# Gated linear attention in a hybrid decoder step: four output tiles, decay logits as row tiles behind the first projection piece, state updates as row tiles of 32

## The chip, the core and the metric

The kernel runs on one core of one Trainium2 chip. The metric is the device time of one execution in microseconds (us), lower is better; the numbers given are medians over executions. One execution was also recorded by the hardware profiler, and its trace gives the durations used below.

## The reference, cut to what matters

The reference is one inference step of a one-layer decoder over a prompt (1024 tokens and 16 meta tokens) and a sample group (8 sequences of 8 new tokens), 1104 tokens in all. The layer has two branches from one input projection, sparse attention and gated linear attention (GLA); both are projected, gated, merged and followed by a feed-forward block. The change lies in the stage that computes the GLA recurrence and, beside it, the projection of the attention branch.

```
loga = log_sigmoid(a1 @ w_gla_a2 + b_gla_a) / 16           # a1: rank 16
b = cumsum(loga within a chunk)                            # chunks of 64, 16 or 8 tokens
q_d, k_d = q * DK**-0.5 * exp(b), k * exp(-b)
attn = tril(q_d @ k_d.T);  o = attn @ v + q_d @ s_prev
s = exp(b_last) * s + (k * exp(b_last - b)).T @ v          # per head and chunk, DK 128, DV 256
gated = sigmoid(gate) * (att @ w_proj_attn)                # done piece by piece in the same stage
```

There are 4 GLA heads. For the prompt the state s is carried over 17 chunks; each of the 8 samples has one chunk of 8 tokens and a state of its own.

## The kernel before, in words

The kernel is written by hand: each engine has its own instruction list, and semaphores order them. The order within an engine is the order of its list. Five barriers separate the stages; the change lies between the barriers numbered 4 and 5 (1410 to 1677 us of the trace).

In this stage the lists are as follows, for each head h of 4.

- **TensorE** (lines 1161 to 1267). `project(h, q)` is one piece of the attention projection: 24 matmuls of 368 columns, for q from 0 to 5. Even pieces accumulate in PSUM bank 7, odd ones in bank 3, so piece q waits until VectorE has read piece q-2 (`pa_ev`). TensorE runs pieces 0 and 1, waits for the end of the head before (`ga_head`; for head 0 for the loads counted by `ga_set`), forms the decay logits (line 1186: three matmuls of contraction 16, into banks 0, 1, 2; fp32 matmuls stand as two records each in the trace), then runs pieces 2 to 5. It waits for `ga_ready` (decays applied to q and k) and goes through ten tiles: the meta chunk (n = 0), eight tiles of 128 prompt tokens (n = 1 to 8, two chunks each) and the samples (n = 9). Per tile: scores of the next tile (L1202, L1206), a transpose of keys (L1207), two chunk updates of the state (L1249), attention times values (L1260) and queries times state (L1264). The output lands in bank 6, so the next tile's L1260 waits until ScalarE has copied it out (`ga_oe`). For n = 9 it forms eight sample updates (L1235), contraction 64, two per bank half, in banks 4 and 5.
- **ScalarE** (lines 1620 to 1658). It adds the bias to the logits (L1625), takes the exponentials and the logarithm, copies keys, and for each tile squares the output (L1654) and copies it to the staging tile `ostg` (L1655). `ostg` has two slots; before output e it waits for the store of output e-2 (`ga_oo`).
- **VectorE** (lines 2101 to 2196). It runs the decay chain (L2121 to L2150) with `pa_gated(h, q)` (L2105: gate times piece q, which frees the bank) put between its steps: piece 0 before the logits are used, piece 1 behind the first step, piece 2 behind the scan, 3, 4 and 5 behind the next steps. Then come the masks and the state updates (L2180), and at the end the samples' state updates (L2191).
- **SP** issues the loads and stores. At the stage's start it loads the gates, `a1T`, `wa2`, the bias `ba` (all counted by `ga_set`), then for each head q, k, v, and the sample states (`ga_in`, awaited by VectorE before L2130). During the tiles it stores the outputs in order (L761); behind output 0 it stores the gated pieces and loads the next weight unit (L535), which waits until GpSimd has split the unit before it; behind output 3 it loads the next head's gates. After the samples' updates it stores the states (L772, L773), waits for that store, and loads the next head.
- **GpSimd** splits a weight unit into two parts once TensorE has finished the unit whose slot it takes (piece 5 of the head).

Of the kernel before, what the change touches and what calls it, by code (L numbers as in the profile page):

```python
# [17 lines left out]
BF16 = mybir.dt.bfloat16  # L18
I32 = mybir.dt.int32
ALU = mybir.AluOpType  # L20
ACT = mybir.ActivationFunctionType
AX = mybir.AxisListType

P = 128
D = 1024
KC = D // P
SEQ, META, DB, DS = 1024, 16, 8, 8
TP = SEQ + META
TS = DB * DS
T = TP + TS  # L30
NT = -(-T // P)
N3 = T // 3
# [5 lines left out]
GH, DK, DV, CH = 4, 128, 256, 64  # L38
RANK = 16
# [122 lines left out]
L_POOL = [t for t in range(NT) if t not in L_OWN]  # L162


def rows_of(t):
    return min(P, T - t * P)

# [17 lines left out]
def build(nc, x_all, cache_k, cache_v, cache_kidx, state, page_table, ln_p, w_stream, w_a2, b_a,  # L185
# [3 lines left out]
    with top:  # L189
# [11 lines left out]
        def sem(name):  # L201
            return top.enter_context(nc.semaphore(name))
# [10 lines left out]
        o_d = dram("o_d", (T, D))  # L213
        a1_d = dram("a1_d", (RANK, T))
# [4 lines left out]
        ps = top.enter_context(nc.psum_tensor("ps", [P, 8, 512], F32))  # L219
# [31 lines left out]
        with ExitStack() as att:  # L251
# [41 lines left out]
            ax = [kT3[:, 3, 0:TP], kT3[:, 2, 0:TP], axk[:, 0:TP], axq[:, 0, 0:TP]]  # L293
        gq, gk, kd, zz, bb, a1T, reset, gv, gvs, s0, sx, kem, qdm, at, ken, wa2, ba, dec, bd64, ostg, gst = region(
            ("gq", [P, T]), ("gk", [P, T]), ("kd", [P, T]), ("zz", [P, T]), ("bb", [P, T]),
            ("a1T", [RANK, T]), ("reset", [P, T], BF16), ("gv", [P, NT, DV]), ("gvs", [TS, DV]),
            ("s0", [P, DB, DV]), ("sx", [P, 4, DV]), ("kem", [TS, DB, DK]), ("qdm", [P, 576]),
            ("at", [P, 2, CH]), ("ken", [P, 2, DK]), ("wa2", [RANK, 512]), ("ba", [P, GH]),
            ("dec", [P, 25]), ("bd64", [TS, CH]), ("ostg", [P, 2, DV]), ("gst", [P, 2, T]))
        oin, ogin, gnb = region(("oin", [P, 4, D]), ("ogin", [P, 4, D]), ("gnb", [P, DV]))  # L300
        gst2, pst2, m_hi, m_lo = region(("gst2", [P, 2, T]), ("pst2", [P, 2, T]), ("m_hi", [P, KC, T], F32R),
                                        ("m_lo", [P, KC, T], F32R))
# [68 lines left out]
            sem(n) for n in ("ga_lg", "ga_at", "ga_am", "ga_kn", "ga_u", "ga_s", "ga_o", "ga_oe", "ga_head"))  # L371
        ga_so, ga_q = sem("ga_so"), sem("ga_q")
        pa_mm, pa_ev, pa_out = sem("pa_mm"), sem("pa_ev"), sem("pa_out")
        ga_oo = [sem("ga_oo0"), sem("ga_oo1")]
        po_in = [sem(f"po_in{i}") for i in range(4)]
        po_set, po_v, po_sd, po_sl, po_ok, po_tr, po_hi, po_lo = (
            sem(n) for n in ("po_set", "po_v", "po_sd", "po_sl", "po_ok", "po_tr", "po_hi", "po_lo"))
# [151 lines left out]
        def _(sp):  # L529
# [28 lines left out]
            for t in range(NT):  # L558
                r = rows_of(t)
# [51 lines left out]
            for t in range(NT):  # L611
                sp.wait_ge(kn_ok, t + 1)
                src, s = knat[t % 2], kn_out[t % 2]
# [126 lines left out]
                    sp.dma_start(gst[:, c, :], gate_d[at0:at0 + P, :]).then_inc(g_in[c], 16)  # L740

            load_head_gates(0)
            sp.dma_start(a1T[:, :], a1_d).then_inc(ga_set, 16)
            sp.dma_start(wa2[:, :], w_a2).then_inc(ga_set, 16)
            sp.dma_start(ba[:, :], b_a.rearrange("(h p) -> p h", p=P), allow_slow_non_contiguous=True).then_inc(ga_set, 16)
            for h in range(GH):
                if h:
                    sp.wait_ge(ga_head, h)
                    sp.wait_ge(ga_so, 32 * h)
                sp.dma_start(gq[:, :], qT_d[1024 + DK * h:1024 + DK * h + DK, :]).then_inc(ga_in, 16)  # L750
                sp.dma_start(gk[:, :], qT_d[1536 + DK * h:1536 + DK * h + DK, :]).then_inc(ga_in, 16)
                cols = gvog_d[:, DV * h:DV * h + DV]
                sp.dma_start(gv[:, 0:8, :], cols[0:SEQ, :].rearrange("(t p) c -> p t c", p=P)).then_inc(ga_in, 16)
                sp.dma_start(gv[0:META, 8, :], cols[SEQ:TP, :]).then_inc(ga_in, 16)
                sp.dma_start(gvs[:, :], cols[TP:T, :]).then_inc(ga_in, 16)
                sp.dma_start(s0[:, :, :], state[:, h, :, :].rearrange("b p v -> p b v")).then_inc(ga_in, 16)

                for n, (i, at0, r) in enumerate([OT[8]] + OT[:8] + [OT[9]]):
                    e = 10 * h + n
                    sp.wait_ge(ga_oe, e + 1)  # L760
                    sp.dma_start(o_d[at0:at0 + r, DV * h:DV * h + DV], ostg[:r, e % 2, :]).then_inc(ga_oo[e % 2], 16)  # L761
                    if n == 0:
                        sp.wait_ge(pa_ev, 6 * (h + 1))
                        for c in range(2):
                            at0 = P * (2 * h + c)
                            sp.dma_start(part_d[at0:at0 + P, :], gst[:, c, :]).then_inc(pa_out, 16)
                        load_unit(U_PG + h, (U_PG + h) % 2, U_PG + h - 1)
                    if n == 3 and h + 1 < GH:
                        sp.wait_ge(pa_out, 32 * (h + 1))
                        load_head_gates(h + 1)  # L770
                sp.wait_ge(ga_s, 26 * (h + 1))
                sp.dma_start(st_p[h, :, :], sx[:, 0, :]).then_inc(ga_so, 16)  # L772
                sp.dma_start(st_s[:, h, :, :].rearrange("b p v -> p b v"), s0[:, :, :]).then_inc(ga_so, 16)  # L773
            sp.wait_ge(ga_so, 32 * GH)
            sp.wait_ge(pa_out, 32 * GH)
            sp.wait_ge(ga_oo[0], 16 * 20)
            sp.wait_ge(ga_oo[1], 16 * 20)
            barrier(sp, 5)


# [35 lines left out]
        def _(pe):  # L816
# [360 lines left out]
            for h in range(GH):  # L1177

                project(h, 0)
                project(h, 1)  # L1180
                if h == 0:
                    pe.wait_ge(ga_set, 48)
                else:
                    pe.wait_ge(ga_head, h)
                for n in range(3):
                    last = pe.matmul(ps[:, n, 0:N3], wa2[:, DK * h:DK * h + DK], a1T[:, N3 * n:N3 * n + N3],
                                     start=True, stop=True)
                last.then_inc(ga_lg, 1)
                for q in range(2, 6):
                    project(h, q)  # L1190
                pe.wait_ge(ga_ready, h + 1)
                order = [OT[8]] + OT[:8] + [OT[9]]
# [17 lines left out]
                for n in range(10):  # L1210
# [8 lines left out]
                    if n == 9:  # L1219
                        pe.wait_ge(ga_q, h + 1)  # L1220
                        pe.wait_ge(ga_oe, e)
                        out = ps[:TS, 6, 0:DV]
                        pe.matmul(out, at[:TS, e % 2, :], gvs[:, :], start=True, stop=False)
                        for b in range(DB // 2):
                            for half in range(2):
                                b2, rows = b + 4 * half, slice(32 * half, 32 * half + 32)
                                last = pe.matmul(ps[rows, 6, 0:DV], qdm[:, TS * b2 + 32 * half:TS * b2 + 32 * half + 32],
                                                 s0[:, b2, :], start=False, stop=b == DB // 2 - 1)
                        last.then_inc(ga_o, 1)
                        for half in range(4):  # L1230

                            pe.wait_ge(ga_s, 26 * h + 17 + 2 * max(half - 1, 0))
                            for m in range(2):
                                b = 2 * half + m
                                last = pe.matmul(ps[:, 4 + half % 2, DV * m:DV * m + DV], kem[:, b, :], gvs[:, :],  # L1235
                                                 start=True, stop=True)
                            last.then_inc(ga_u, 1)
                        continue
# [148 lines left out]
        def _(act):  # L1387
# [231 lines left out]

            for c in range(2):  # L1620
                sigmoid(gst, c, 16, 0)
            act.wait_ge(ga_set, 48)
            for h in range(GH):
                act.wait_ge(ga_lg, h + 1)
                act.activation(zz[:, :].rearrange("p (n m) -> p n m", m=N3), ps[:, 0:3, 0:N3], ACT.Identity,  # L1625
# [12 lines left out]
                for n in range(11):  # L1638
                    if n < 10:
                        i, at0, r = order[n]  # L1640
                        e = 10 * h + n
                        act.wait_ge(ga_at, e + 1)
                        if e >= 2:

                            act.wait_ge(ga_o, e - 1)
                            act.wait_ge(ga_u, 13 * h + n - 1 if n >= 2 else 13 * h)
                        act.activation(ken[:r, e % 2, :], ps[:r, 2 + e % 2, 0:DK], ACT.Copy).then_inc(ga_kn, 1)
                    if n:
                        i, at0, r = order[n - 1]
                        e = 10 * h + n - 1  # L1650
                        act.wait_ge(ga_o, e + 1)
                        if e >= 2:
                            act.wait_ge(ga_oo[e % 2], 16 * (e // 2))
                        act.activation(zz[:r, 0:DV], ps[:r, 6, 0:DV], ACT.Square, accum_out=ssq[:r, i, h:h + 1])  # L1654
                        act.activation(ostg[:r, e % 2, :], ps[:r, 6, 0:DV], ACT.Copy).then_inc(ga_oe, 1)  # L1655
                if h + 1 < GH:
                    for c in range(2):
                        sigmoid(gst, 2 * h + 2 + c, 16, 0)
# [65 lines left out]
        def _(dve):  # L1724
# [392 lines left out]
            for h in range(GH):  # L2117
# [67 lines left out]
                dve.tensor_tensor(kem[:, :, :], ken[:TS, (10 * h + 9) % 2, :][:, None, :].broadcast_to((TS, DB, DK)),  # L2185
                                  bsel[:, :].unsqueeze(2).broadcast_to((TS, DB, DK)), ALU.mult).then_inc(ga_q, 1)
                dve.wait_ge(ga_o, 10 * h + 10)
                for b in range(DB):
                    if b % 2 == 0:
                        dve.wait_ge(ga_u, 13 * h + 9 + b // 2 + 1)  # L2190
                    dve.scalar_tensor_tensor(s0[:, b, :], s0[:, b, :], dec[:, 17 + b:18 + b],  # L2191
                                             ps[:, 4 + (b // 2) % 2, DV * (b % 2):DV * (b % 2) + DV],
                                             ALU.mult, ALU.add).then_inc(ga_s, 1)
                dve.drain().then_inc(ga_s, 1)
                dve.wait_ge(ga_oe, 10 * h + 10)
                dve.drain().then_inc(ga_head, 1)
# [183 lines left out]
```

## Time and profile before

| | |
|---|---|
| time, median of 3 executions | 2764.67 us |
| lowest and highest | 2763.70 and 2772.04 us |
| span of the profiled execution | 2768.7 us, 43058 instructions |
| TensorE busy | 2490.2 us, 90% of the span |
| VectorE, ScalarE, GpSimd busy | 48%, 25%, 27% |

The page shows a span from the first to the last instruction; it gives no separate time for what lies around it. TensorE is the engine that is busy nearly all the time, so the few stretches in which it waits or runs at a lower granted clock are what a change of order can win. A busy share says nothing of which wait ends last in a stretch: for that the waits and the order of time are read, stage by stage.

### The profile page before, as it was taken

What the parts mean: (1) busy time and instruction counts of PE and PEld (TensorE: products, weight loads), DVE (VectorE), ACT (ScalarE), POOL (GpSimd) and SP (SyncE); (2) the same over time, 40 slices, a digit from 0 to 9 for tenths busy, and PEclk for the clock granted to TensorE, in tenths of its full rate; (3) what the DMA queues carried; (4) which work ended last, traced back from release to release, by engine and by line L of the source; (5) the groups of instructions that cost most, each with busy time, mean ns of one, the idle gap of its engine ahead of it and who ended that gap; (6) DMA issues with size and microseconds to landing.
All of it is one profiled execution on the core that took longest, in us unless ns stands there. A gap on an engine that the chain in (4) does not pass through costs nothing.

```text
span 2768.7 us, 43058 instructions
## 1 busy us (share of the span) xinstructions
PE 2490.2 (90%) x16835; PEld 2197.0 (79%) x16835; DVE 1341.5 (48%) x2739; ACT 686.5 (25%) x1187; POOL 751.9 (27%) x582
## 2 busy tenths in 40 slices
PE   3978999995989998989978884999999999999996
PEld 2968888995878887867756663999889889898884
DVE  6036999998367776223354446234331222312227
ACT  3025211110334554212243333111301101011111
POOL 5221222232120100234411110235434434334343
PEclk9979999998999999999988995999999999999998
DMA  5132231221422210155544435240111110111101
GB/s 207 48 101 68 79 115 70 92 92 47 114 73 67 59 36 25 58 196 206 205 166 139 149 117 181 97 158 23 46 46 46 45 44 31 45 45 45 45 30 65
DMA packets 147817, 244.08 MB, mean 88 GB/s; under 512 B 42530, under 2 KB 115395, under 8 KB 138307
## 3 DMA queue, kind: packets, MB, share of 16 engines
q1 hardware_dynamic: 114050, 178.85, 19.8%
q0 software_dynamic: 9216, 33.56, 3.5%
q10 hardware_dynamic: 24384, 29.40, 3.0%
q8 instruction: 110, 1.80, 0.3%
q14 instruction: 57, 0.46, 0.1%
HBM read 180.01 MB, written 59.08 MB: 86 GB/s over the span
## 4 chain that ended last, share of the span: by engine, by line
PE 66%; DVE 21%; ACT 3%; DMA 3%; issue 3%; DVEq 2%; SPq 1%; POOL 1%; POOLq 0%; ACTq 0%; PEldq 0%
DVE masks L1860 7%; PE ps L1373 5%; PE ps L1374 5%; PE ps L1372 5%; PE ps L1353 4%; PE ps L1352 4%; PE ps L1354 4%; DVE maskS L1860 3%; PE ps L912 3%; PE ps L913 3%; PE ps L1039 3%; PE ps L914 3%; PE ps L1021 2%; PE ps L829 2%; PE ps L830 2%
## 5 line engine op out<-in xcount | busy, mean ns | idle before, releaser
L427 POOL TENSOR_TENSOR pool_go<-pool_go 128x1 f32<-128x1 f32 x73 | 16.8, 230 | 1652.6 <-PE ps L914 638.6
L2296 DVE TENSOR_TENSOR res<-res,ps 128x512 f32<-128x512 f32 (+1 forms) x270 | 184.8, 687 | 516.5 <-PE ps L1374 516.5
L432 POOL TENSOR_TENSOR w_lo<-raw,w_hi 128x512 fp32r<-128x512 f32 x292 | 383.9, 1346 | 21.6 <-issue 11.8
L912 PE MATMUL ps<-xt_hi,w_hi 128*128 128x368 f32 x768 | 260.5, 339 | 4.3 <-ACT kT L1462 4.2
L913 PE MATMUL ps<-xt_lo,w_hi 128*128 128x368 f32 x768 | 255.9, 333 | 0.0
L914 PE MATMUL ps<-xt_hi,w_lo 128*128 128x368 f32 x768 | 255.1, 332 | 0.0
L1353 PE MATMUL ps<-m_lo,w_hi 128*128 128x368 f32 x720 | 237.7, 330 | 0.0
L1354 PE MATMUL ps<-m_hi,w_lo 128*128 128x368 f32 x720 | 237.2, 329 | 0.0
L1352 PE MATMUL ps<-m_hi,w_hi 128*128 128x368 f32 x720 | 237.2, 329 | 0.0
L1372 PE MATMUL ps<-w_hi,a_hi 128*128 128x512 f32 (+1 forms) x576 | 227.0, 394 | 8.6 <-DVE res L2296 8.6
L1374 PE MATMUL ps<-w_lo,a_hi 128*128 128x512 f32 (+1 forms) x576 | 227.0, 394 | 0.0
L1373 PE MATMUL ps<-w_hi,a_lo 128*128 128x512 f32 (+1 forms) x576 | 226.8, 394 | 0.0
L904 PE MATMUL ps<-w_hi,xt_hi 128*128 128x256 f32 (+1 forms) x648 | 184.3, 284 | 30.7 <-DVEq L386 27.8
L1860 DVE TENSOR_SCALAR_CACHE_REDUCE masks<-isc,take 128x272 bf16<-128x272 f32 (+6 forms) x231 | 191.3, 892 | 3.2
L1462 ACT ACTIVATE kT<-ps 128x368 f32<-128x368 f32 (+1 forms) x168 | 73.5, 437 | 464.7 <-PE ps L914 269.0
L1704 ACT ACTIVATE rl<-ps 128x1104 f32<-128x1104 f32 x32 | 35.1, 1096 | 614.6 <-PE ps L1354 606.7
L905 PE MATMUL ps<-w_hi,xt_lo 128*128 128x256 f32 (+1 forms) x648 | 183.3, 283 | 0.0
L906 PE MATMUL ps<-w_lo,xt_hi 128*128 128x256 f32 (+1 forms) x648 | 183.1, 283 | 0.0
L912 PEld LDWEIGHTS ps<-xt_hi,w_hi 128*128 128x128 f32 x768 | 146.1, 190 | 19.0 <-issue 15.3
L904 PEld LDWEIGHTS ps<-w_hi,xt_hi 128*128 128x128 f32 (+1 forms) x648 | 120.4, 186 | 32.9 <-DVEq L386 28.1
L913 PEld LDWEIGHTS ps<-xt_lo,w_hi 128*128 128x128 f32 x768 | 146.0, 190 | 0.4 <-issue 0.2
L914 PEld LDWEIGHTS ps<-xt_hi,w_lo 128*128 128x128 f32 x768 | 146.1, 190 | 0.0
(332 smaller groups left out, 5878.4 us busy)
## 6 DMA issues: line engine op xcount, KB each, us to landing
raw<-w_stream SPq DMA_DIRECT2D x73, 1024.0 KB, 4.9
qT_d<-kT ACTq DMA_DIRECT2D x48, 184.0 KB, 1.9
gate_d<-kT ACTq DMA_DIRECT2D x48, 184.0 KB, 1.9
gst<-gate_d SPq DMA_DIRECT2D x16, 552.0 KB, 4.9
gvog_d<-kT ACTq DMA_DIRECT2D x64, 128.0 KB, 1.9
qraw<-qT_d SPq DMA_DIRECT2D x64, 128.0 KB, 2.9
part_d<-gst SPq DMA_DIRECT2D x8, 552.0 KB, 3.4
pst<-part_d SPq DMA_DIRECT2D x8, 552.0 KB, 6.2
```

Of the source, the lines that this page charges most:

```text
L432: last = pool.tensor_tensor(w_lo[:, s, part], raw[:, s, part], w_hi[:, s, part].bitcast(F32), ALU.subtract)
L904: pe.matmul(out, xt_hi[:, k, cols], w_hi[:, s, w], start=k == 0, stop=False)
L912: pe.matmul(out, hi, xt_hi[:, k, cols], start=k == 0, stop=False)
L913: pe.matmul(out, hi, xt_lo[:, k, cols], start=False, stop=False)
L914: last = pe.matmul(out, lo, xt_hi[:, k, cols], start=False, stop=k == KC - 1)
L1352: pe.matmul(out, hi, m_hi[:, k, cols], start=k == 0, stop=False)
L1353: pe.matmul(out, hi, m_lo[:, k, cols], start=False, stop=False)
L1354: last = pe.matmul(out, lo, m_hi[:, k, cols], start=False, stop=k == KC - 1)
L1372: pe.matmul(out, a_hi[:, a, k, cols], w_hi[:, s, w], start=k == 0, stop=False)
L1373: pe.matmul(out, a_lo[:, a, k, cols], w_hi[:, s, w], start=False, stop=False)
L1374: last = pe.matmul(out, a_hi[:, a, k, cols], w_lo[:, s, w], start=False, stop=k == 1)
L1860: dve.tensor_scalar(m, x, take[:r, j:j + 1].bitcast(F32), None, compare, ALU.add, accum_out=cnt[:r, j:j + 1])
```

## The change

It does three things.

1. The staging tile `ostg` has four slots in place of two; ScalarE waits for the store of output e-4.
2. The decay logits are issued behind `project(h, 0)` in place of `project(h, 1)`, so that five pieces follow them. `a1T` is laid out as three blocks of 368 tokens on partitions 0, 32 and 64, with a copy of `wa2` on each, so that the three matmuls use three row groups. SP issues six loads in place of two for this.
3. The samples' updates, eight matmuls of contraction 64, become matmuls of contraction 32: samples b and b+4 in two row groups, each pair into two different banks (`u_bank`), and VectorE updates the samples in the order 0, 4, 1, 5, 2, 6, 3, 7.

```diff
+def u_bank(half, m):
+    return 2 * m if half % 2 else 4 + m
...
-            ("a1T", [RANK, T]), ("reset", [P, T], BF16), ("gv", [P, NT, DV]), ("gvs", [TS, DV]),
+            ("a1T", [80, N3]), ("reset", [P, T], BF16), ("gv", [P, NT, DV]), ("gvs", [TS, DV]),
...
-            ("dec", [P, 25]), ("bd64", [TS, CH]), ("ostg", [P, 2, DV]), ("gst", [P, 2, T]))
+            ("dec", [P, 25]), ("bd64", [TS, CH]), ("ostg", [P, 4, DV]), ("gst", [P, 2, T]))
...
-            sp.dma_start(a1T[:, :], a1_d).then_inc(ga_set, 16)
-            sp.dma_start(wa2[:, :], w_a2).then_inc(ga_set, 16)
+            for n in range(3):
+                rows = slice(32 * n, 32 * n + RANK)
+                sp.dma_start(a1T[rows, :], a1_d[:, N3 * n:N3 * n + N3]).then_inc(ga_set, 16)
+                sp.dma_start(wa2[rows, :], w_a2).then_inc(ga_set, 16)
...
-                    sp.dma_start(o_d[at0:at0 + r, DV * h:DV * h + DV], ostg[:r, e % 2, :]).then_inc(ga_oo[e % 2], 16)
+                    sp.dma_start(o_d[at0:at0 + r, DV * h:DV * h + DV], ostg[:r, e % 4, :]).then_inc(ga_oo[e % 4], 16)
...
                 project(h, 0)
-                project(h, 1)
                 if h == 0:
-                    pe.wait_ge(ga_set, 48)
+                    pe.wait_ge(ga_set, 16 * 7)
                 else:
                     pe.wait_ge(ga_head, h)
                 for n in range(3):
-                    last = pe.matmul(ps[:, n, 0:N3], wa2[:, DK * h:DK * h + DK], a1T[:, N3 * n:N3 * n + N3],
-                                     start=True, stop=True)
+                    rows = slice(32 * n, 32 * n + RANK)
+                    last = pe.matmul(ps[:, n, 0:N3], wa2[rows, DK * h:DK * h + DK], a1T[rows, :], start=True, stop=True)
                 last.then_inc(ga_lg, 1)
-                for q in range(2, 6):
+                for q in range(1, 6):
                     project(h, q)
...
                             for m in range(2):
-                                b = 2 * half + m
-                                last = pe.matmul(ps[:, 4 + half % 2, DV * m:DV * m + DV], kem[:, b, :], gvs[:, :],
+                                rows = slice(32 * m, 32 * m + 32)
+                                last = pe.matmul(ps[:, u_bank(half, m), 0:DV], kem[rows, half + 4 * m, :], gvs[rows, :],
                                                  start=True, stop=True)
...
-                        if e >= 2:
-                            act.wait_ge(ga_oo[e % 2], 16 * (e // 2))
+                        if e >= 4:
+                            act.wait_ge(ga_oo[e % 4], 16 * (e // 4))
...
-                for b in range(DB):
-                    if b % 2 == 0:
-                        dve.wait_ge(ga_u, 13 * h + 9 + b // 2 + 1)
-                    dve.scalar_tensor_tensor(s0[:, b, :], s0[:, b, :], dec[:, 17 + b:18 + b],
-                                             ps[:, 4 + (b // 2) % 2, DV * (b % 2):DV * (b % 2) + DV],
-                                             ALU.mult, ALU.add).then_inc(ga_s, 1)
+                for half in range(4):
+                    dve.wait_ge(ga_u, 13 * h + 9 + half + 1)
+                    for m in range(2):
+                        b = half + 4 * m
+                        dve.scalar_tensor_tensor(s0[:, b, :], s0[:, b, :], dec[:, 17 + b:18 + b],
+                                                 ps[:, u_bank(half, m), 0:DV], ALU.mult, ALU.add).then_inc(ga_s, 1)
```

## Rows read from the trace of the kernel before

**Rows 1.** Waits of the stage, 1410 to 1680 us: total us, times, longest.

```profile
ACT zz L1654 <- DMA o_d<-ostg: 17.0, 4, 5.2
PE ps L1260 <- ACT ostg L1655: 11.0, 4, 3.7
PE ps L1172 <- DVE gst L2105: 9.4, 4, 2.4
```

**Rows 2.** First score matmul (L1202) and sample updates (L1235), one pair per head.

```profile
L1202 PE MATMUL ps<-gq,kd x4: 176/204/222, 1443.1 to 1467.3; 128*16 128x16 f32 x2, 128*64 128x64 f32 x2
L1235 PE MATMUL ps<-gvs,kem x16: 376/376/480, 1473.2 to 1477.0; 64*128 64x256 f32 x16
...
L1202 PE MATMUL ps<-gq,kd x4: 176/204/222, 1507.9 to 1531.1; 128*16 128x16 f32 x2, 128*64 128x64 f32 x2
L1235 PE MATMUL ps<-gvs,kem x16: 376/376/480, 1537.0 to 1540.8; 64*128 64x256 f32 x16
...
L1202 PE MATMUL ps<-gq,kd x4: 176/204/222, 1571.8 to 1595.2; 128*16 128x16 f32 x2, 128*64 128x64 f32 x2
L1235 PE MATMUL ps<-gvs,kem x16: 376/376/480, 1601.1 to 1604.9; 64*128 64x256 f32 x16
...
L1202 PE MATMUL ps<-gq,kd x4: 176/204/222, 1635.9 to 1661.3; 128*16 128x16 f32 x2, 128*64 128x64 f32 x2
L1235 PE MATMUL ps<-gvs,kem x16: 376/376/480, 1667.2 to 1670.9; 64*128 64x256 f32 x16
```

**Rows 3.** Stretches: length, busy PE, PEld, DVE, ACT, POOL (count), PEclk, DMA, GB/s.

```profile
1477.33:1485.50 8.17, 8.17 (x49) 8.02 (x48) 1.52 (x4) 0.22 (x1) 0.00 (x0) 1.00 0.59 175
1498.30:1508.00 9.70, 9.70 (x50) 9.44 (x50) 6.82 (x13) 2.89 (x3) 0.00 (x0) 0.84 0.01 2
1464.00:1473.00 9.00, 7.79 (x58) 3.52 (x58) 4.45 (x9) 2.57 (x11) 0.00 (x0) 1.00 0.16 56
```

**Rows 4.** Timeline of TensorE in head 0, the tiles' state updates (start, us, line).

```profile
1446.00 0.70 PE L1249 MATMUL ps<-gv,ken 64*128 64x256 f32 x4
...
1451.94 0.70 PE L1249 MATMUL ps<-gv,ken 64*128 64x256 f32 x4
...
1454.18 0.70 PE L1249 MATMUL ps<-gv,ken 64*128 64x256 f32 x4
...
1458.95 1.23 PE L1249 MATMUL ps<-gv,ken 64*128 64x256 f32 x4
...
1467.72 0.70 PE L1249 MATMUL ps<-gv,ken 64*128 64x256 f32 x4
```

**Rows 5.** Timeline of ScalarE in head 2: output 3.

```profile
1585.10 0.38 ACT L1654 ACTIVATE zz<-ps 128x256 f32<-128x256 f32 x1 [5.21 <-DMA o_d<-ostg]
```

**Rows 6.** Timeline of head 0: logits on TensorE, two steps of VectorE's chain.

```profile
1421.27 2.12 PE L1186 MATMUL ps<-a1T,wa 16*128 16x368 f32 x6
...
1434.78 1.31 DVE L2130 SCALAR_TENSOR_TENSOR gq<-gq,zz 128x1104 f32<-128x1104 f32 x1 [0.83 <-ACT zz L1632]
...
1436.51 0.54 DVE L2105 TENSOR_TENSOR gst<-ps,gst 128x368 f32<-128x368 f32 x1 [0.19 <-issue]
```

**Rows 7.** Timeline of head 0's end: sample updates on TensorE and VectorE.

```profile
1475.40 1.99 PE L1235 MATMUL ps<-gvs,kem 64*128 64x256 f32 x8 [0.17 <-DVE s L2191]
...
1476.57 1.74 DVE L2191 SCALAR_TENSOR_TENSOR s<-s,dec,ps 128x256 f32<-128x256 f32 x4 [0.43 <-PE ps L1235]
```

**Rows 8.** SP's issues behind head 1, and landing of the last load (KB, us).

```profile
1542.16 0.34 SPq L772 DMA_DIRECT2D st_p<-sx  x1
...
1550.71 0.76 SPq L756 DMA_DIRECT2D s<-state  x1
...
s<-state SPq DMA_DIRECT2D x1, 1024.0 KB, 9.4
```

**Rows 9.** SP's issues at the stage's start, and landing of the bias (KB, us).

```profile
1411.39 0.43 SPq L743 DMA_DIRECT2D a1T<-a_d  x1
1411.86 0.42 SPq L744 DMA_DIRECT2D wa<-w_a  x1
1412.63 0.40 SPq L745 DMA_DIRECT2D ba<-b_a  x1
...
ba<-b_a SPq DMA_DIRECT2D x1, 2.0 KB, 4.4
```

More of the change, by code:

```diff
@@ L295, in build @@
             ("gq", [P, T]), ("gk", [P, T]), ("kd", [P, T]), ("zz", [P, T]), ("bb", [P, T]),
-            ("a1T", [RANK, T]), ("reset", [P, T], BF16), ("gv", [P, NT, DV]), ("gvs", [TS, DV]),
+            ("a1T", [80, N3]), ("reset", [P, T], BF16), ("gv", [P, NT, DV]), ("gvs", [TS, DV]),
             ("s0", [P, DB, DV]), ("sx", [P, 4, DV]), ("kem", [TS, DB, DK]), ("qdm", [P, 576]),
-            ("at", [P, 2, CH]), ("ken", [P, 2, DK]), ("wa2", [RANK, 512]), ("ba", [P, GH]),
-            ("dec", [P, 25]), ("bd64", [TS, CH]), ("ostg", [P, 2, DV]), ("gst", [P, 2, T]))
+            ("at", [P, 2, CH]), ("ken", [P, 2, DK]), ("wa2", [80, 512]), ("ba", [P, GH]),
+            ("dec", [P, 25]), ("bd64", [TS, CH]), ("ostg", [P, 4, DV]), ("gst", [P, 2, T]))
         oin, ogin, gnb = region(("oin", [P, 4, D]), ("ogin", [P, 4, D]), ("gnb", [P, DV]))
@@ L373, in build @@
         pa_mm, pa_ev, pa_out = sem("pa_mm"), sem("pa_ev"), sem("pa_out")
-        ga_oo = [sem("ga_oo0"), sem("ga_oo1")]
+        ga_oo = [sem(f"ga_oo{i}") for i in range(4)]
         po_in = [sem(f"po_in{i}") for i in range(4)]
@@ L775, in _ @@
             sp.wait_ge(pa_out, 32 * GH)
-            sp.wait_ge(ga_oo[0], 16 * 20)
-            sp.wait_ge(ga_oo[1], 16 * 20)
+            for s in range(4):
+                sp.wait_ge(ga_oo[s], 16 * 10)
             barrier(sp, 5)
@@ L1621, in _ @@
                 sigmoid(gst, c, 16, 0)
-            act.wait_ge(ga_set, 48)
+            act.wait_ge(ga_set, 16 * 7)
             for h in range(GH):
@@ L1651, in _ @@
                         act.wait_ge(ga_o, e + 1)
-                        if e >= 2:
-                            act.wait_ge(ga_oo[e % 2], 16 * (e // 2))
+                        if e >= 4:
+                            act.wait_ge(ga_oo[e % 4], 16 * (e // 4))
                         act.activation(zz[:r, 0:DV], ps[:r, 6, 0:DV], ACT.Square, accum_out=ssq[:r, i, h:h + 1])
-                        act.activation(ostg[:r, e % 2, :], ps[:r, 6, 0:DV], ACT.Copy).then_inc(ga_oe, 1)
+                        act.activation(ostg[:r, e % 4, :], ps[:r, 6, 0:DV], ACT.Copy).then_inc(ga_oe, 1)
                 if h + 1 < GH:
```

## The prediction

> **What bounds the kernel now.** I read the busy time by engine first: TensorE is busy 90% of the span, so only its waits and its stretches at the lower clock can be won. Then I read the waits of the one stage that the change touches. Three of them matter [rows 1]: ScalarE waits four times, 17.0 us in all, for a store of `ostg`; TensorE waits behind it four times, 11.0 us, for the bank that ScalarE has not emptied; and TensorE waits four times, 9.4 us, at a projection piece for VectorE's gate product. The number four says: once per head. Then I read the order of time, head by head. A head falls into two parts, and rows 2 give their bounds: the **tiles** (first score matmul to first sample update) take 30.1, 29.1, 29.3 and 31.3 us, together 119.8; the **front** (sample updates, pieces, logits, decay chain, up to the next head's first score) takes 34.7, 34.8 and 34.8 us. Head 0's front begins with the stage.
>
> Last I looked at the granted clock. Behind a wait it falls: in the stretch behind the wait at piece 4 it is 0.84 [rows 3], and two pieces take 9.7 us there where two others take 8.17 at full clock. Each wait therefore costs more than its length.
>
> **Part 1, four staging tiles.** The tiles run freely where nothing waits: state update to state update is 2.24 us (1451.94 to 1454.18 [rows 4]). From the first score to tile 1's update is 2.9 us (1443.1 to 1446.0 [rows 2, 4]), then seven steps, 15.7, then 5.5 from tile 8's update to the sample updates (1467.7 to 1473.2). A free pass is 24.1 us, four are 96.4, against 119.8: at most 23.4 us. What now holds output 3 is the store of output 1, which SP issues late because the weight load ahead of it in the same queue waits for GpSimd's split, and which shares the DMA engines with 2 MB of other traffic. In head 2 it lands at 1585.1 [rows 5], 13.3 us after the first score [rows 2]. With four slots it is output 5 that needs it: update of tile 5 at 2.9 + 4 x 2.24 = 11.9, and three groups of about 0.65 (the four-record group of rows 4 is 0.70) until its output stands, 13.8. So the wait goes, with half a microsecond to spare; the next stores have one step more each.
>
> What stays is the clock. In head 0 two free steps, tile 1 to tile 3, took 5.94 us in place of 4.48 [rows 4] with no store in the way: a low-clock stretch cost 1.5. I count this for two heads of four, 3.0 us (ends: none, and all four with 6.0). **Gain 20.4 us.**
>
> **Part 2, the logits earlier.** Two things change, order and length. Order: the decay chain takes 11.4 us from the end of the logits (1421.27 + 2.12 = 1423.4) to the product with q, and 8.3 from there to the first score at 1443.1 [rows 2, 6], 19.7 in all. Before, four pieces (16.3 us) lie beside it, and piece 4 waits for piece 2's gate, which stands behind the scan in VectorE's list. Now five pieces lie beside it, 5 x 4.09 = 20.4 [rows 3]. Piece 4 is reached after three pieces, 12.3 us, and the gate it needs lies ahead of the q product at 11.4; piece 5 is reached at 16.4, and its gate (the one at 1436.51 + 0.54, 13.7 after the logits [rows 6]) is done. So the wait at a piece goes, and the low clock behind it. VectorE's gate of piece 1 now waits for that piece, 4.1 us after the logits; behind it stands the chain step that waits longer for ScalarE anyway (the chain of the first two exponentials), so nobody is late.
>
> Length: the six logit records take 2.12 us, 0.34 each. The nearest row for two row groups at work together is the four-record group of the state updates, 0.70 us, 256 columns [rows 4], against 1.99 for eight records of the one-group sample updates [rows 7]: a ratio of about 0.7 per record, and less with a third group. I take 1.3 us (ends: 2.1, no gain, and 0.9). The Trainium skill (TensorE: Matmul & The Clock Gate, Part 3, measured speedup vs the span model) has row tiles start some 4 ns apart and span hardly more than one matmul; by that the logits would take about 0.9 us, estimated from two passes of one record, and the sum would be about 1.5 us better.
>
> **Part 3, samples' updates.** Half 0 takes 0.70 in place of 1.0 us, half 2 waits for the first pair of VectorE's updates [rows 7], which begin 0.4 earlier; an update is 0.43. Half 0 done at 0.7, first pair at 1.8, half 2 to 2.45, second pair at 2.6, half 3 to 3.3. TensorE leaves after 3.3 us in place of 4.1, VectorE ends 0.7 earlier. Ends: no gain, and 1.2.
>
> **The front of heads 1 to 3, summed.** Updates 3.3, piece 0 4.1, gap 0.2, logits 1.3: logits end at 8.9. TensorE alone then is through at 8.9 + 0.2 + 20.4 = 29.5. But the q product needs the head's loads. Behind head 1, SP stores the states at 1542.16, the last load is issued at 1550.71 and lands 9.4 later [rows 8], 18.0 after the store's issue. That issue comes at 5.1 after the first sample update, now at 4.4: landing at 22.4, where the chain is ready for it at 20.3. That is **a new wait of up to 2 us**, hidden before by the second piece; with it the first score is at 22.4 + 8.3 = 30.7. Between 29.5 and 30.7 I take 30.1. Against 34.8: 4.7 each, **14.1 us**. The end of the previous head, which the logits also await, comes at 4.4 plus a drain, well before 7.6.
>
> **Head 0's front.** Piece 0 ends 4.1 + 0.2 before 1421.27, at 1417.0. Four more issues on SP at 0.45 (issues 0.47 apart [rows 9]) push the bias from 1412.63 to 1414.4; with its 4.4 us to land that is 1418.8, with no queueing at all 1417.2 would do. I take 1418.2, logits to 1419.5, five pieces to 1440.1, against 1443.1: **3.0 us** (ends 2.4 and 4.0). The head's loads move back by the same 1.8 us; they have until 1430.9. Head 3's updates end 0.7 earlier, **0.7 us**, and the state store behind them moves along to the stage's end.
>
> **Sum:** 20.4 + 14.1 + 3.0 + 0.7 = 38.2 us. The profiled span is 2768.7, so it should become 2730.5; it is 4.0 above the median 2764.67, inside the runs' spread of 2763.7 to 2772.04, and what lies around the span I leave as it is. From the median: **2726.5 us**. Everything behind the stage starts at a barrier and shifts with it.
>
> **Rivals.**
> - *The row tiles bring nothing* (they run one after the other). Then logits cost 0.85 and updates 0.8 more: 1.1 more per front for three heads, 0.85 at head 0, 0.7 at the end, 33 us in all, 2731. For: their columns are as many as before. Against: the two-group rows [rows 4].
> - *The store wait comes back at output 5.* The margin is 0.5 us; if the tighter schedule delays the store by 2.5, each head waits 2 and loses 1.5 to the clock: 14 us less, gain 24, 2740. For: the same queue and the same 2 MB; against: two more steps of time.
> - *The front does not shrink*, since VectorE's list or the loads hold it: only the tiles gain, 2744. Against: the chain's own rows [rows 6].
> - *Slower: the clock stays low through the tiles.* With four waits gone and narrower matmuls, the stage offers TensorE less dense work in places. A low-clock group takes 1.23 where a full-clock one takes 0.70 [rows 4], so a step takes 3.9 in place of 2.24; eight steps in four heads cost 54 us. That eats 41.2 (38.2 and the 3.0 already counted) from the 25th of 32 steps on; with all of them the time is 2777. Against: the last steps of head 0 run at 1.00, the 2.4 GHz level, for 9 us [rows 3]. The Trainium skill (TensorE: Matmul & The Clock Gate, Part 1) calls the low level the default that activity lifts; by that rule this rival is the one to fear, and the rows at 1.00 speak against it.
> - *Both gains fail* (a wait takes each one's place): no change.
>
> **How the numbers follow.** Forecast 0.68, row tiles without gain 0.10, store wait back 0.10, front held 0.06, nothing 0.03, slower 0.03. All but the last two are faster by over 0.3% (8.3 us, about what a measurement of this kernel can tell): 0.94, 0.03, 0.03. The best end has no low clock, no load wait and the short loads at head 0: 38.2 + 3.0 + 1.8 + 1.0 = 44, 2721, and 5 for the spread of runs: 2716. The far end takes in the store wait and nearly the held front: 2743.
>
> **What would show it.** The wait of ScalarE for the store and that of TensorE for the gate product gone from the waits; tiles of about 25 us and fronts of about 30 in all heads; a wait of the q product (L2130) for loads of one or two microseconds in heads 1 to 3; logits of about 1.3 us. Wrong would be: a wait at output 5, clock below 1.00 through a whole pass of tiles, or a gap behind piece 5 of over a microsecond.

## The result and the profile after

The changed kernel takes 2740.89 us (median of 4, 2736.25 to 2742.87) against 2764.18 us (with a fourth execution of the kernel before); the ratio is 0.9909, 95% interval 0.9896 to 0.9922. That is a gain of about 25 us by the ratio, 23 between the medians, where 38 were forecast: inside the range, 2 us from its far end, and short of the likeliest case. The profiled span went from 2768.7 to 2738.3 us.

Between the start of the stage (first projection matmul) and its end (the first load behind barrier 5) lay 266.7 us before; now it is 239.6 (1409.2 to 1648.8). The stage thus gives 27.1 of the 30.4 us by which the spans differ; the rest lies before it and behind it, 1 to 2 us each way, as between other runs. From here on the stage is compared, since single durations in it repeat to a few hundredths of a microsecond. Each kernel has one trace, though. That of the kernel before is a long execution: its span, 2768.7 us, is above its median time, where the changed kernel's span, 2738.3, lies 1.8 us below the time of the same execution. So a gain against the kernel before comes out up to 5 us larger from the traces than from the times. And head 0, which the first three experiments leave as in the changed kernel but for waits that hold nothing up there, varies among these four by 0.5 us in its front and by 1.5 in its tiles.

Which waits went and which came is read from the waits of the stage, with the total in us, how often, and the longest (PEld is TensorE's weight load). The stage's first matmul and the first load behind it come before them (start, duration):

```profile
1409.17 0.68 PE L1179 MATMUL ps<-xt_hi,w_hi 128*128 128x368 f32 x1 [5.93 <-DVEq L391]
1648.81 0.34 SPq L788 DMA_DIRECT2D gnb<-gnorm  x1
...
DVE gq L2136 <- DMA s<-state: 9.6, 3, 3.3
PE ps L1208 <- DVEq L2156: 9.5, 3, 4.5
PEld ps L1266 <- ACT ostg L1661: 9.0, 27, 0.3
...
PE ps L1193 <- DMA ba<-b_a: 2.2, 1, 2.2
```

The three waits of [rows 1] are gone: ScalarE waits for no store, TensorE for no gate product at a piece, and the wait for the emptied bank is down to 0.3 us per tile, at the weight load. Three others stand in the list. VectorE's q product waits in heads 1 to 3 for the load of the sample states, as the prediction had it. Behind it TensorE waits for the end of the decay chain (`ga_ready`), up to 4.5 us; the prediction had at most 1.2 us there (30.7 less 29.5) and named over a microsecond as a sign of being wrong. And head 0's logits wait 2.2 us for the bias.

Sample updates (L1241), logits (L1193) and first scores (L1208), answering to [rows 2, 6, 7], in the timeline of TensorE: the bounds of the four heads, and between them more of what follows the end of head 1 (start, duration, line, count, idle time before):

```profile
1438.47 0.21 PE L1208 MATMUL ps<-gq,kd 128*16 128x16 f32 x2
...
1462.57 1.13 PE L1241 MATMUL ps<-gvs,kem 32*128 32x256 f32 x8
...
1492.70 0.21 PE L1208 MATMUL ps<-gq,kd 128*16 128x16 f32 x2 [1.56 <-DVEq L2156]
...
1519.60 1.13 PE L1241 MATMUL ps<-gvs,kem 32*128 32x256 f32 x8
1521.35 1.48 PE L1241 MATMUL ps<-gvs,kem 32*128 32x256 f32 x8 [0.61 <-DVE s L2198]
1522.76 0.44 PE L1179 MATMUL ps<-xt_hi,w_hi 128*128 128x368 f32 x1
...
1526.99 0.89 PE L1193 MATMUL ps<-a1T,wa 16*128 16x368 f32 x6
...
1551.64 0.21 PE L1208 MATMUL ps<-gq,kd 128*16 128x16 f32 x2 [3.40 <-DVEq L2156]
...
1578.62 1.13 PE L1241 MATMUL ps<-gvs,kem 32*128 32x256 f32 x8
...
1611.85 0.23 PE L1208 MATMUL ps<-gq,kd 128*16 128x16 f32 x2 [4.52 <-DVEq L2156]
...
1639.58 1.13 PE L1241 MATMUL ps<-gvs,kem 32*128 32x256 f32 x8
```

The updates leave TensorE after 3.2 us (1519.60 to 1522.76); the six logit records take 0.89 us where they took 2.12 [rows 6]. With all heads read in this way (front and tiles as the prediction bounds them), forecast and measurement are, in us:

| part | before | forecast | measured |
|---|---|---|---|
| front of head 0 | 32.5 | 29.5 | 29.3 |
| fronts of heads 1, 2, 3 | 34.6, 34.8, 34.8 | 30.1 each | 30.1, 32.0, 33.2 |
| tiles of heads 0, 1, 2, 3 | 30.1, 29.2, 29.3, 31.3 | 24.1 each, and 3.0 in all for the clock | 24.1, 26.9, 27.0, 27.7 |
| last updates to the stage's end | 10.1 | 9.4 | 9.2 |

Head 0's front is met within 0.2 us, head 1's exactly. What is missing is 5.0 us in the fronts of heads 2 and 3 and 6.3 us in the tiles (105.7 in all in place of 99.4): 11.3 us, of which the better front of head 0 and the end of the stage give a little back. The difference between 38.2 and 27.1 is 11.1.

**The tiles.** The granted clock by stretch of the changed kernel (length, busy time of PE, PEld, DVE, ACT, POOL, then PEclk, DMA share, GB/s), whole pass of head 0, then head 3's idle time and the stretch behind it:

```profile
1438.50:1462.60 24.10, 22.59 (x167) 10.78 (x166) 11.87 (x29) 8.55 (x37) 6.97 (x6) 1.00 0.51 183
...
1607.00:1612.00 5.00, 0.48 (x4) 0.15 (x3) 4.32 (x4) 0.52 (x1) 4.44 (x4) 0.89 0.00 0
1612.00:1616.00 4.00, 3.85 (x17) 1.59 (x15) 1.30 (x4) 0.96 (x5) 3.39 (x3) 0.50 0.00 0
1616.00:1620.00 4.00, 4.00 (x18) 1.81 (x18) 1.19 (x3) 0.92 (x5) 0.00 (x0) 0.50 0.56 219
```

In head 0, where piece 5 runs straight into the first score, a whole pass runs at 1.00 (2.4 GHz). In head 3, behind 4.5 us without a matmul, the first 8 us of the pass run at 0.50 (1.2 GHz).

**The fronts.** Head 2's and head 3's chain takes longer than [rows 6] had it behind the q product. The last steps of VectorE's chain and GpSimd beside them, in heads 1, 2 and 3 (`pool_go` is the small step with which GpSimd opens a split):

```profile
1491.20 1.31 DVE L2153 TENSOR_TENSOR gk<-gk,zz 128x1104 f32<-128x1104 f32 x1 [0.49 <-ACT zz L1642]
1491.22 1.34 POOL L432 TENSOR_TENSOR pool_go<-pool_go 128x1 f32<-128x1 f32 x1 [45.41 <-PE ps L1181]
...
1548.45 1.31 DVE L2153 TENSOR_TENSOR gk<-gk,zz 128x1104 f32<-128x1104 f32 x1 [0.49 <-ACT zz L1642]
1549.68 1.88 DVE L2154 COPY qdm<-gq 128x64 f32<-128x64 f32 x1
...
1548.52 2.99 POOL L433 CAST w_hi<-raw 128x2048 fp32r<-128x2048 f32 x1
...
1607.55 3.05 DVE L2153 TENSOR_TENSOR gk<-gk,zz 128x1104 f32<-128x1104 f32 x1 [0.49 <-ACT zz L1642]
1610.52 1.25 DVE L2154 COPY qdm<-gq 128x64 f32<-128x64 f32 x1
...
1607.54 1.89 POOL L433 CAST w_hi<-raw 128x2048 fp32r<-128x2048 f32 x1
1609.58 5.81 POOL L437 TENSOR_TENSOR w_lo<-raw,w_hi 128x512 fp32r<-128x512 f32 x4
```

In heads 0 and 1 the product with k takes 1.31 us and the copy 0.19; in head 1 it is GpSimd that loses, since its first step began 0.02 us behind the k product and took 1.34 us in place of 0.19. In head 2 GpSimd's cast, 1.89 us elsewhere, takes 2.99 and the copy ends with it (1549.68 + 1.88 = 1551.56, against 1551.51). In head 3 the cast began 0.01 us ahead of the k product, and that stood for the whole of the cast: 1.89 and its own 1.31 make 3.2, the row says 3.05. The copy behind it, 1.25 us, lies beside GpSimd's subtractions (5.81 us for four, 4.93 in head 2). The Trainium skill (SBUF — State Buffer, Who interferes with whom) says that VectorE and GpSimd share a pair of ports that one of them holds for a whole instruction while the other waits; these rows agree, with 1.7 us lost in head 2 and 1.74 + 1.06 = 2.8 in head 3. Before the change GpSimd began its split when the chain was over or nearly so (at 1442.46 in head 0, with the k product from 1441.60 to 1442.91); now piece 5, which starts the split, ends before the chain does.

### The profile page after: what moved, and what is told of

It is laid out like the page before. It is cut to its first block, busy times and chain, and to the rows that moved or that the text cites. A ratio compares the mean times of both kernels' runs of the same rounds, so it can differ in the third digit from the quotient of the medians.

```text
span 2738.3 us, 43061 instructions
## 1 busy us (share of the span) xinstructions
PE 2469.3 (90%) x16835; PEld 2180.4 (80%) x16835; DVE 1348.5 (49%) x2739; ACT 686.6 (25%) x1187; POOL 755.8 (28%) x582
## 4 chain that ended last, share of the span: by engine, by line
PE 65%; DVE 22%; DMA 4%; DVEq 2%; ACT 2%; issue 2%; SPq 1%; POOL 1%; POOLq 0%; ACTq 0%; PEldq 0%
DVE masks L1866 7%; PE ps L1380 5%; PE ps L1379 5%; PE ps L1378 5%; PE ps L1359 4%; PE ps L1358 4%; PE ps L1360 4%; DVE maskS L1866 3%; PE ps L919 3%; PE ps L920 3%; PE ps L1046 3%; PE ps L921 3%; PE ps L1028 2%; PE ps L836 2%; PE ps L837 2%
## 5 line engine op out<-in xcount | busy, mean ns | idle before, releaser
L911 PE MATMUL ps<-w_hi,xt_hi 128*128 128x256 f32 (+1 forms) x648 | 184.2, 284 | 30.7 <-DVEq L391 27.8
```

Of the source, the lines that this page charges most:

```text
L911: pe.matmul(out, xt_hi[:, k, cols], w_hi[:, s, w], start=k == 0, stop=False)
```

## The experiments

Each experiment is the kernel before or the changed kernel with one edit. The theory (A in the expectations): the new load wait was sized rightly, and it drags two costs behind it, a collision of ports and a low clock in the tiles.

### The loads counted apart

The changed kernel, with q and k counted on a counter of their own (an older one that stands at 64), so that the q product doesn't wait for v and the states; TensorE and VectorE await those ahead of the tiles.

```diff
-                sp.dma_start(gq[:, :], ...).then_inc(ga_in, 16)
-                sp.dma_start(gk[:, :], ...).then_inc(ga_in, 16)
+                sp.dma_start(gq[:, :], ...).then_inc(vn_in[0], 16)
+                sp.dma_start(gk[:, :], ...).then_inc(vn_in[0], 16)
...
-                dve.wait_ge(ga_in, 96 * (h + 1))
+                dve.wait_ge(vn_in[0], 64 + 32 * (h + 1))
...
                 pe.wait_ge(ga_ready, h + 1)
+                pe.wait_ge(ga_in, 64 * (h + 1))
...
                 order = [OT[8]] + OT[:8] + [OT[9]]
+                dve.wait_ge(ga_in, 64 * (h + 1))
```

> The changed kernel, with the loads of q and k counted apart from those of v and the sample states, so that VectorE's product with q (heads 1 to 3) waits for the first two loads alone. Theory A (the new wait for the last load costs twice: 3.0 to 3.3 us of wait per head, then port collisions with GpSimd's split and a low TensorE clock at the start of the tiles, because TensorE idles 1.6 to 4.5 us behind piece 5): the wait at the q product is gone, fronts of heads 1 to 3 fall from 30.1, 32.0 and 33.3 us to about 28, the tiles from about 27 to 24.1 to 25, stage about 18 us shorter than in the changed kernel, time about 0.984 of the kernel before. Rival B (the tiles are slow at their start for their own sparse matmuls, not for the idle time): fronts shrink by 10 us in all, tiles stay at 27, time about 0.987. Rival C (the loads hold everything, the consumers of v and the states then wait as long): no gain on the changed kernel, 0.991.

Measured: 2724.99 us, ratio 0.9854 (0.9837 to 0.9871). The stage takes 223.0 us, 16.6 less than in the changed kernel and 43.7 less than before. The q product (start, duration, idle time) waits for ScalarE alone in every head; here heads 1 to 3, and TensorE's first scores, which stand without an idle time:

```profile
1481.40 1.31 DVE L2137 SCALAR_TENSOR_TENSOR gq<-gq,zz 128x1104 f32<-128x1104 f32 x1 [0.83 <-ACT zz L1639]
1535.47 1.31 DVE L2137 SCALAR_TENSOR_TENSOR gq<-gq,zz 128x1104 f32<-128x1104 f32 x1 [0.83 <-ACT zz L1639]
1589.47 1.31 DVE L2137 SCALAR_TENSOR_TENSOR gq<-gq,zz 128x1104 f32<-128x1104 f32 x1 [0.83 <-ACT zz L1639]
...
1490.28 0.21 PE L1209 MATMUL ps<-gq,kd 128*16 128x16 f32 x2
...
1544.35 0.21 PE L1209 MATMUL ps<-gq,kd 128*16 128x16 f32 x2
...
1598.35 0.21 PE L1209 MATMUL ps<-gq,kd 128*16 128x16 f32 x2
```

The fronts are 28.5 us in all three heads. The tiles, by stretch (same columns as above):

```profile
1437.70:1461.80 24.10, 22.59 (x167) 10.80 (x166) 11.86 (x29) 8.56 (x37) 6.97 (x6) 1.00 0.51 183
1490.30:1515.85 25.55, 24.05 (x166) 11.34 (x165) 11.94 (x29) 8.56 (x37) 6.96 (x6) 0.93 0.50 172
1544.30:1569.80 25.50, 24.00 (x165) 11.41 (x164) 11.93 (x29) 8.56 (x37) 6.96 (x6) 0.93 0.50 173
1598.30:1622.40 24.10, 22.59 (x165) 10.78 (x164) 11.94 (x29) 8.56 (x37) 6.96 (x6) 1.00 0.38 136
```

The 16.6 us are 9.9 from the fronts of heads 1 to 3 (95.4 to 85.5, and 0.2 in head 0) and 6.5 from the tiles (105.7 to 99.2). Rival C falls: nobody waits for the later loads. Rival B, tiles that stay at 27, falls too; but in heads 1 and 2 a stretch at the low clock stays, 1.4 to 1.5 us each, with no idle time of TensorE ahead of it. This version beats both kernels; against the changed one the intervals don't overlap.

### GpSimd's split held back

The changed kernel, where GpSimd awaits the end of the decay chain before it splits the unit that piece 5 releases.

```diff
-            split_units(U_PA + 1, U_FF - 1)
...
+            for h in range(GH):
+                u = U_PA + 2 + h
+                pool.wait_ge(ga_ready, h + 1)
+                split(u % 2, 16 * (u // 2) + 16, u - 1)
...
```

> The changed kernel, with GpSimd's split of the next weight unit in each head held back until the decay chain is done. Theory A (GpSimd and VectorE collide in the last two chain steps of heads 2 and 3, where the k product took 3.05 in place of 1.31 us and the copy into the sample queries 1.88 and 1.25 in place of 0.19): both steps are back at 1.31 and 0.19 in every head, fronts of heads 2 and 3 fall by 1.7 and 2.8 us to about 30.2 and 30.5; the tiles stay near 27 since TensorE still idles behind piece 5; 4 to 5 us gained on the changed kernel. Rival: the long steps come from something else (the loads, ScalarE) and stay as they are; no gain.

Measured: 2734.25 us, ratio 0.9885 (0.9866 to 0.9905; the changed kernel's interval overlaps), stage 234.2 us, 5.4 less than the changed kernel. VectorE's last steps and GpSimd's start in heads 2 and 3 (start, duration, line):

```profile
1548.02 1.31 DVE L2160 TENSOR_TENSOR gk<-gk,zz 128x1104 f32<-128x1104 f32 x1 [0.49 <-ACT zz L1649]
1549.25 0.19 DVE L2161 COPY qdm<-gq 128x64 f32<-128x64 f32 x1
1549.54 0.19 POOL L432 TENSOR_TENSOR pool_go<-pool_go 128x1 f32<-128x1 f32 x1 [50.88 <-DVEq L2163]
...
1604.57 1.31 DVE L2160 TENSOR_TENSOR gk<-gk,zz 128x1104 f32<-128x1104 f32 x1 [0.49 <-ACT zz L1649]
1605.80 0.19 DVE L2161 COPY qdm<-gq 128x64 f32<-128x64 f32 x1
```

Both steps are back at 1.31 and 0.19 us: the collision is shown. From the start of the q product to the first score it is 8.3 us in heads 1 to 3, where heads 2 and 3 of the changed kernel have 10.0 and 11.1. The fronts are 30.4, 31.0 and 29.6 us, together 4.4 less than in the changed kernel; that they are not the expected 30.2 and 30.5 in heads 2 and 3 comes from the last load, which lands 22.7 and 21.2 us behind the first sample update. The wait of the q product stays (9.7 us in all, three times), TensorE still idles behind piece 5 (the waits give 4.4 us in three), and the tiles stay at 27.0, 27.0 and 26.9. The start of these passes, clock in the last column but two:

```profile
1491.50:1496.00 4.50, 4.19 (x19) 1.85 (x21) 1.32 (x5) 1.34 (x6) 4.29 (x4) 0.61 0.00 0
1549.50:1554.00 4.50, 4.21 (x19) 1.86 (x21) 1.34 (x5) 1.35 (x6) 4.32 (x4) 0.61 0.00 0
1606.00:1611.00 5.00, 4.66 (x25) 2.19 (x25) 1.96 (x6) 1.55 (x6) 4.76 (x5) 0.75 0.06 22
```

So 1.0 us of idle time, in head 3, went with as slow a pass as 3.4 us did in head 2 of the changed kernel.

### The idle time filled

The changed kernel, where TensorE runs matmuls that nobody reads behind piece 5: 9, 20 and 27 in heads 1, 2 and 3.

```diff
+                if h:
+                    pe.wait_ge(pa_ev, 6 * h + 5)
+                    for k in range((0, 9, 20, 27)[h]):
+                        pe.matmul(ps[:, 7, 0:N3], xt_hi[:, k % KC, 0:P], xt_hi[:, k % KC, 0:N3],
+                                  start=True, stop=True)
                 pe.wait_ge(ga_ready, h + 1)
```

> The changed kernel, with the idle time of TensorE behind piece 5 filled by matmuls whose result nobody reads: 9, 20 and 27 in heads 1, 2 and 3 (about 1.5, 3.3 and 4.5 us). Nothing else moves, so the fronts should stay at about 30, 32 and 33 us. Theory A (the idle time lowers the clock of the tiles): granted clock 1.00 from the first score on, tiles at 24.1 to 24.7 in place of about 27 in heads 1 to 3, 6 to 9 us gained in all by adding useless work. Rival B (the tiles' own sparse start lowers it): tiles unchanged, time the same or up to 1 us longer.

Measured: 2732.96 us, ratio 0.9887 (0.9866 to 0.9908; the changed kernel's interval overlaps), stage 233.3 us, 6.4 less than the changed kernel although TensorE does 56 useless matmuls more. Fronts 30.0, 33.0 and 33.0, tiles:

```profile
1437.80:1463.40 25.60, 24.10 (x167) 11.37 (x166) 11.86 (x29) 8.58 (x37) 6.96 (x6) 0.93 0.50 172
1493.40:1517.15 23.75, 22.52 (x165) 10.78 (x164) 11.42 (x28) 8.58 (x37) 5.98 (x5) 1.00 0.55 185
1550.15:1575.65 25.50, 23.99 (x164) 11.22 (x165) 11.87 (x29) 8.58 (x37) 4.94 (x4) 0.93 0.52 173
1608.70:1632.40 23.70, 22.47 (x165) 10.77 (x164) 11.42 (x28) 8.58 (x37) 3.81 (x4) 1.00 0.41 139
```

Heads 1 and 3 run the whole pass at 1.00, in 23.7 us; in head 2 and in head 0, which the edit doesn't touch, the clock falls once, and the pass takes 25.5 us. The idle time is what slowed the start of the tiles, by 3.2 and 4.0 us in heads 1 and 3 (26.9 and 27.7 to 23.7; against the free pass of 24.1 it is 2.8 and 3.6), and a part of that comes by itself in some heads. The expectation of 24.1 to 24.7 in all three heads was too tidy.

The 20 passes of the changed kernel, of the three experiments so far and of the four tiles alone (below) agree. Behind 1.0 to 4.5 us of idle time six passes took 26.9 to 27.7 us; behind 0.8 us or less eight took 23.7 to 24.1 and six about 25.5.

That nothing else moves did not hold. Head 3's chain, and the first score behind the added matmuls (L1200):

```profile
1604.21 1.31 DVE L2158 TENSOR_TENSOR gk<-gk,zz 128x1104 f32<-128x1104 f32 x1 [0.49 <-ACT zz L1647]
1605.44 0.19 DVE L2159 COPY qdm<-gq 128x64 f32<-128x64 f32 x1
...
1604.73 4.03 PE L1200 MATMUL ps<-xt_hi 128*128 128x368 f32 x23
1608.69 0.21 PE L1213 MATMUL ps<-gq,kd 128*16 128x16 f32 x2
```

In head 3 the collision cost the chain nothing, because GpSimd's first step began 0.10 us behind the k product and waited itself (1.27 us in place of 0.19). The chain was done at 1605.6, and the added matmuls held TensorE until 1608.7: some 3 us of this front are the filling itself.

### Each part by itself

The kernel before with four output tiles and nothing else (`ostg` and its counters as in the change):

> The kernel before with four output tiles and nothing else. My prediction's step: the store waits (17.0 us on ScalarE) are gone, tiles fall from 119.8 us in all to between 97 and 103, fronts stay at 34.7, so 17 to 23 us gained, ratio 0.992 to 0.994. Rival (the store wait comes back at output 5, half a microsecond of margin): tiles at 27 or more with a wait of ScalarE for a store, 10 us gained.

Measured: 2744.89 us, ratio 0.9923 (0.9905 to 0.9941), stage 246.2 us, 20.5 less than before. The tiles take 25.5, 24.1, 25.5 and 24.1 us, 99.2 in all, the fronts stay at 34.8. No wait for a store is left; the forecast's 20.4 us for this part is met, with the low clock in two heads of four.

The kernel before with the logits behind piece 0 and nothing else:

```diff
                 project(h, 0)
-                project(h, 1)
...
-                for q in range(2, 6):
+                for q in range(1, 6):
```

> The kernel before with the logits issued behind piece 0 and nothing else (two output tiles, one row group, old sample updates). Theory A (the load wait grows with every microsecond that the front is shortened, since the loads start at the end of the head before): logits end at about 10.6 us after the first sample update, q product ready at 22, loads landed at 22 to 23, so a wait of at most 1 us at the q product, no wait at a piece, TensorE idle under 1 us behind piece 5; fronts of heads 1 to 3 about 31.4 in place of 34.8, head 0's 29.5 in place of 32.5, tiles still held by the store at 29 to 31: about 12 us gained, ratio 0.995 to 0.996. Rival (the move itself brings the load wait of 3 us whatever the lengths): fronts 33 and a wait of 3 us at the q product, 6 us gained.

Measured: 2752.8 us, ratio 0.9961 (0.9947 to 0.9976), stage 251.1 us, 15.6 less than before in the traces, 11 by the times. Fronts 29.2, 30.7, 31.2 and 30.7, tiles 119.2 in all. The wait at the q product is 4.1 us in three, at most 2.0, of which 0.83 each time is the wait for ScalarE that stands there in [rows 6]:

```profile
DVE gq L2129 <- DMA s<-state: 4.1, 3, 2.0
```

The load thus adds 0.1 to 1.2 us, about the 1 us expected and less than the rival's 3: shorter waits with a longer front, as the theory has it.

The kernel before with the row tiles alone (logits and sample updates), order and two output tiles as before:

> The kernel before with the row tiles of the logits and of the sample updates, order and output tiles as before. Logits should take 0.9 in place of 2.1 us and the sample updates leave TensorE after about 3 in place of 4.1 us, VectorE's updates end 0.7 earlier. Theory A (these lengths stand on the path of the front, and the second piece still covers the loads): fronts of heads 1 to 3 about 32.5 in place of 34.8 with the wait at piece 4 kept at 2.3 us and no wait for loads, about 8 us gained in all, ratio 0.997. Rival (the front is paced by the decay chain and the loads, so shorter matmuls bring nothing): fronts 34 to 35, under 3 us gained.

Measured: 2755.59 us, ratio 0.9972 (0.996 to 0.9984), stage 258.5 us, 8.2 less than before. Fronts 32.6, 32.0 and 34.1, the wait at piece 4 kept at 9.4 us in four, one for a load that adds 0.04 us. Head 3's front is the longer one by a low clock in its first piece (0.50 from 1602 to 1604).

The three parts give 20.5 + 15.6 + 8.2 = 44.3 us by themselves and 27.1 together. Counting the loads apart gives 43.7: nearly the whole sum is there once the wait for the last load is out. The times say the same: 21 + 11 + 8 = 40 by themselves, 25 together, 40 with the loads apart.

## Why the prediction was right, and where it was short

The range held, in part by luck: its far end, 2743, was built from the store wait and a held front, and neither came. Rival "store wait at output 5", at 2740, even has the measured time, and only the waits tell that it was not this rival. Of the signs of being wrong one came: a gap of over a microsecond behind piece 5, in heads 1 to 3. The tiles of 26.9 to 27.7 us there are not the 25 that were to show it either.

- **Four staging tiles, 20.4 us:** right by itself (20.5). The margin at output 5 held: no pass of the changed kernel waits for a store. Of the half microsecond 0.13 us was left in head 0 (the store landed at 1452.20, ScalarE's square began at 1452.33). In the version with the loads apart one pass does wait for a store, for 1.41 us where ScalarE stands idle 1.33 anyway. Rival "store wait at output 5" falls.
- **The order of the logits:** right. The wait at piece 4 is gone in the changed kernel, and the move alone gives 15.6 us in the traces, 11 by the times.
- **Row tiles:** right in sign, the logits mis-sized at 1.3 us; they take 0.89. The estimate of about 0.9 us by the Trainium skill's rule on row tiles (TensorE: Matmul & The Clock Gate, Part 3, measured speedup vs the span model) is the better price, and the ratio that I drew from two-group rows was too dear. The eight sample updates take about 3.2 us against the 3.3 forecast. Rival "row tiles bring nothing" falls with 8.2 us.
- **The new load wait:** right in place and nearly in size. The last load was put at 22.4 us behind the first sample update; the q product starts at 21.8 to 22.1, and at 19.6 with the loads apart. Of the 3.0 to 3.3 us in the list of waits 0.83 would be there for ScalarE anyway [rows 6], so the load adds 2.2 to 2.5 us where "up to 2 us" was written; as the logits are shorter, the chain stands ready earlier, at 19.6 in place of 20.3.
- **The step that failed** is the sum of the fronts of heads 1 to 3, "between 29.5 and 30.7 I take 30.1", 14.1 us, with the clock's "3.0 us" for two heads of four behind it. Measured are 8.8 us (104.2 to 95.4) and, for the clock, 9.3 (105.7 less four free passes of 24.1). Both took a late chain to cost its own lateness and no more. A late chain also leaves the end of piece 5 ahead of the end of the chain. From there two things follow that I had not looked for. GpSimd starts its split at piece 5 and meets VectorE's last two steps: 1.7 and 2.8 us, nearly the whole excess of the fronts of heads 2 and 3 (1.9 and 3.1), and the held-back split takes it away. TensorE stands idle for 1.6 to 4.5 us, and the tiles behind it begin at the low clock: 2.8 to 3.6 us per head in place of 1.5 in half of them, and filling the idle time takes it away in two of the three heads. I had read from [rows 3] that a wait costs more than its length, and did not apply it to the wait that I myself forecast.
- **Head 0:** a gain of 3.0 forecast, 3.2 measured; the wait for the bias was 2.2 us where 1.2 were counted, made up by the shorter logits and by five pieces that took 20.3 us behind them where 20.6 were counted.
- **Rival "clock low through the tiles":** falls as a way to a slower kernel; the low stretch ends 8 to 10 us into the pass in head 3, where it is longest, and does not last through a pass.

What stays open: why the clock falls in some passes, at a cost of about 1.5 us, with little or no idle time ahead of them. It came in heads 1 and 2 with the loads apart, in heads 0 and 2 with the idle time filled and with the four tiles alone, and in head 0 of the kernel before [rows 4]; no run here was made for it.

## What to carry to other kernels

When a chain is moved earlier, look at what was hidden behind its old place: here loads that start at a fixed event and were awaited all together through one counter; two counters gave back 16 us. Price a wait on a helper engine by what the busiest engine does meanwhile: its idle time costs again at the low clock, and an engine that is released earlier than before (here GpSimd) may meet another at a shared port. Parts whose gains add up to far more alone than together point to one wait that they share.

## What the runs showed that was not expected

VectorE's 0.19 us copy took 1.88 and 1.25 us, and its 1.31 us product 3.05, when GpSimd's cast or subtraction was running beside it; with GpSimd held back all three were back at their length. Filling 56 matmuls into an idle TensorE made the stage 6.4 us shorter, although in head 3 they ran some 3 us past the end of the chain. Three row groups of 16 ran six logit records in 0.89 us in place of 2.12.
